# Output projection as three passes over high and low parts, with the weights split in the last mixer tile

**Trace summary.** How to read it: one execution, slowest core, us unless ns; L and a number is a source line. 1 busy time by engine, 2 the same in 40 slices (tenths; PEclk the granted TensorE clock), 3 DMA queues, 4 the chain that set the end, 5 groups by cost and what they waited for, 6 DMA issues and landing times.

```text
span 2455.0 us, 31386 instructions
## 1 busy us (share of the span) xinstructions
PE 2189.5 (89%) x9872; PEld 1639.3 (67%) x9873; DVE 1577.9 (64%) x1868; ACT 1204.3 (49%) x1490; POOL 956.9 (39%) x419
## 2 busy tenths in 40 slices
PE   6599999997995999999999999999999999999950
PEld 2356666664554777788788877887778787877840
DVE  1056666655456575687688756875667686756867
ACT  0022222222013475587688745874457675755830
POOL 0311111100123352375467533753335463533754
PEclk9799999997996999999999999999999999999985
DMA  9201111113365596799799966996668796967948
GB/s 341 83 9 52 51 51 51 43 43 132 135 212 177 189 319 196 247 369 331 260 362 382 344 214 231 368 341 214 214 211 318 260 355 219 318 206 245 370 147 307
DMA packets 254056, 547.31 MB, mean 223 GB/s; under 512 B 17100, under 2 KB 17532, under 8 KB 252872
## 3 DMA queue, kind: packets, MB, share of 16 engines
q1 hardware_dynamic: 231656, 478.91, 56.0%
q0 software_dynamic: 15200, 42.84, 5.4%
q10 hardware_dynamic: 7168, 25.17, 2.6%
HBM read 504.85 MB, written 42.02 MB: 223 GB/s over the span
## 4 chain that ended last, share of the span: by engine, by line
PE 75%; DVE 14%; DMA 4%; issue 3%; ACT 2%; POOL 2%; SPq 1%; DVEq 0%; POOLq 0%; ACTq 0%
PE pj L2106 14%; PE pj L2107 13%; PE pj L2108 13%; PE pj L1741 6%; DVE w_lo L1544 5%; PE pj L1903 3%; PE pj L2099 2%; PE gb L2112 2%; PE gb L2111 2%; PE sa L2112 2%; PE sa L2111 2%; DMA rows<-rows_dram,slot_main 2%; PE pj L1721 1%; PE pj L1748 1%; DVE ada_late L1318 1%
## 5 line engine op out<-in xcount | busy, mean ns | idle before, releaser
L700 POOL TENSOR_TENSOR w_lo<-raw,w_hi 128x2048 fp32r<-128x2048 f32 x128 | 643.0, 5037 | 598.1 <-ACT w_hi L944 598.1
L944 ACT CAST w_hi<-raw 128x2048 fp32r<-128x2048 f32 x384 | 720.9, 1912 | 1.6
L1544 DVE TENSOR_TENSOR w_lo<-raw,w_hi 128x2048 fp32r<-128x2048 f32 x256 | 632.6, 2523 | 2.5 <-ACT w_hi L944 0.6
L2106 PE MATMUL pj<-w_hi,xT 128*128 128x512 f32 x1024 | 407.7, 398 | 0.0
L2107 PE MATMUL pj<-w_hi,xT 128*128 128x512 f32 x1024 | 403.3, 394 | 0.0
L2108 PE MATMUL pj<-w_lo,xT 128*128 128x512 f32 x1024 | 402.6, 393 | 0.0
L2106 PEld LDWEIGHTS pj<-w_hi,xT 128*128 128x128 f32 x1024 | 195.2, 191 | 47.3 <-issue 6.4
L2108 PEld LDWEIGHTS pj<-w_lo,xT 128*128 128x128 f32 x1024 | 194.8, 190 | 41.5
L2107 PEld LDWEIGHTS pj<-w_hi,xT 128*128 128x128 f32 x1024 | 195.2, 191 | 40.3
L2106 PE MATMUL pj<-w_hi,actT 128*128 128x512 f32 x512 | 203.0, 396 | 14.4 <-DVE actT L1613 10.0
L1741 PE MATMUL pj<-w_in_sb,hT 128*128 128x512 f32 (+1 forms) x512 | 210.4, 564 | 0.9 <-DVE hT L1147 0.9
(11 more groups left out here) (340 smaller groups left out, 3541.5 us busy)
## 6 DMA issues: line engine op xcount, KB each, us to landing
raw<-in_w_gate SPq DMA_DIRECT2D x128, 1024.0 KB, 7.2
raw<-in_w_up SPq DMA_DIRECT2D x128, 1024.0 KB, 7.3
raw<-in_w_down SPq DMA_DIRECT2D x128, 1024.0 KB, 5.2
rows_dram<-y_out ACTq DMA_DIRECT2D x32, 512.0 KB, 6.9
ada_late<-in_w_ada SPq DMA_DIRECT2D x7, 2048.0 KB
ada<-in_w_ada SPq DMA_DIRECT2D x5, 2048.0 KB
w_in_sb<-in_w_in SPq DMA_DIRECT2D x1, 9280.0 KB, 29.4
rows_dram<-rest_io ACTq DMA_DIRECT2D x32, 256.0 KB, 7.3
```

The lines of the kernel that those rows point to most:

```text
L700: nc.gpsimd.tensor_tensor(w_lo[ci][:], raw[ci][:], w_hi[ci % NHI][:].bitcast(F32), ALU.subtract).then_inc(lo_pool, 1)
L944: nc.scalar.copy(w_hi[ci % NHI][:], raw[ci][:]).then_inc(hi_ready, 1)
L1544: nc.vector.tensor_tensor(w_lo[ci][:], raw[ci][:], w_hi[ci % NHI][:].bitcast(F32), ALU.subtract).then_inc(lo_dve, 1)
L2106: nc.tensor.matmul(main[:], moved[:, k, 0, :], hi, start=False, stop=False)
```

**Old kernel.**

| what | value |
|---|---|
| median time | 2457.49 us |
| the profiled execution's own time | 2456.73 us, span 2455.0 us |
| TensorE products busy | 2189.5 us (89%) |
| VectorE / ScalarE / GpSimd busy | 1577.9 / 1204.3 / 956.9 us |
| low part on GpSimd, 128x2048 | 5037 ns |
| low part on VectorE, 128x2048 | 2523 ns |
| output projection, first and last start of a product | 580.4 and 727.9 us |
| `w_o` issued, and from issue to landing | 557.8 us, 12.9 us |

**Reference program.**

```python
y = jnp.concatenate([y_swa, y_gla], axis=-1) @ w_out[l]      # (1024, 1024) @ (1024, 1024)
x = x + g1 * y
h = rms_norm(x, norm2_g[l]) * (1.0 + sc2) + sh2
x = x + g2 * routed_experts(h, w_router[l], b_router[l], ...)
# in routed_experts
logits = (xt @ w_router + b_router).astype(jnp.float32)
top_vals, top_idx = lax.top_k(logits, TOP_K)
top_w = jax.nn.softmax(top_vals, axis=-1)
```

**Modification.**

`w_o` and the rows are each split into a high part (a cast to fp32r, on ScalarE) and a low part (the difference, on VectorE for the weights, on GpSimd for the rows), and each k takes three products: high rows by high weights, low by high, high by low. The weights are split in four pieces inside the last mixer tile. The buffers are laid out anew, so some writes now wait until all y rows are stored. The first three expert casts and the bias loads come behind the stage's end.

```diff
 
-        w_o = sb(mix, "w_o", [P, KT, D])
-        y_in = [sb(mix, f"y_in{i}", [P, KT, P]) for i in range(2)]
+        whole = ExitStack()
+        w_o = sb(whole, "w_o", [P, KT, D])
+        whole.close()
+        wo_low = sb(mix, "wo_low", [P, KT, D], F32R)
+        wo_high = sb(mix, "wo_high", [P, KT, D], F32R)
+        whole = ExitStack()
+        y_in = [sb(whole, f"y_in{i}", [P, KT, P]) for i in range(2)]
+        whole.close()
+        y_low = [sb(mix, f"y_low{i}", [P, KT, P], F32R) for i in range(2)]
         x_res = [sb(mix, f"x_res{i}", [P, D]) for i in range(2)]
+        y_high = [sb(mix, "y_high0", [P, KT, P], F32R)]
+        w_r = sb(mix, "w_r", [P, KT, NE])
+        br_wide = sb(mix, "br_wide", [P, NE])
+        n2_wide = sb(mix, "n2_wide", [P, D])
+        y_high.append(sb(mix, "y_high1", [P, KT, P], F32R))
         h2 = [sb(mix, f"h2_{i}", [P, D]) for i in range(2)]
         h2T = sb(mix, "h2T", [P, KT, P])
-        w_r = sb(mix, "w_r", [P, KT, NE])
-        n2_wide = sb(mix, "n2_wide", [P, D])
-        br_wide = sb(mix, "br_wide", [P, NE])
         ss2 = sb(mix, "ss2", [P, 2])
...
+        wo_hi, wo_lo, y_hi, y_lo, split_base = hT_lo, hT_hi, sq_squared, skv_squared, NT
+        wo_loaded, wo_base = x_loaded, 16 * NT
...
-            sp.dma_start(w_o[:], a["w_out"][0].rearrange("(k p) n -> p k n", p=P)).then_inc(rt_loaded, 16)
+            sp.dma_start(w_o[:], a["w_out"][0].rearrange("(k p) n -> p k n", p=P)).then_inc(wo_loaded, 16)
             sp.dma_start(w_r[:], a["w_router"][0].rearrange("(k p) e -> p k e", p=P)).then_inc(rt_loaded, 16)
             sp.dma_start(br_wide[:], a["b_router"].broadcast_to([P, NE])).then_inc(rt_loaded, 16)
+            sp.wait_ge(sc_filled, NT)
             sp.dma_start(n2_wide[:], a["norm2_g"].broadcast_to([P, D])).then_inc(rt_loaded, 16)
...
                 load_w(0, 0, ci)
+            for s in range(2):
+                store_c(NT - 2 + s, s)
+
+            sp.wait_ge(slots_ready, 1)
+            for s in range(2):
+                sp.wait_ge(c_stored[s], 16 * NT)
             for j, name in enumerate(("b_gate", "b_up", "b_down")):
                 for group in range(4):
                     sp.dma_start(b_raw[group * NE:(group + 1) * NE, j, :],
                                  a[name][0][:, (group // 2) * WCOLS:(group // 2 + 1) * WCOLS]).then_inc(bias_loaded, 16)
-            for s in range(2):
-                store_c(NT - 2 + s, s)
-
-            sp.wait_ge(slots_ready, 1)
-            for s in range(2):
-                sp.wait_ge(c_stored[s], 16 * NT)
             for ci in range(NW // 2, NW):
                 load_w(0, 0, ci)
             with sp.Fori(1, NE) as b:
...
 
+            def low_y(t, s):
+
+                pool.wait_ge(y_hi, split_base + t + 1)
+                nc.gpsimd.tensor_tensor(y_low[s][:], y_in[s][:], y_high[s][:].bitcast(F32), ALU.subtract).then_inc(y_lo, 1)
+
             norm_in(0)
             rq_pow(0)
             norm_in(1)
@@ -639,7 +656,9 @@
                 ro_pow(m)
             rq_pow(NT - 1)
             ro_pow(NT - 2)
+            low_y(0, 0)
             ro_pow(NT - 1)
+            low_y(1, 1)
 
 
             def r2_pow(t):
@@ -651,6 +670,7 @@
...
             nc.gpsimd.memset(zero_i[:], 0).then_inc(table_zero, 1)
             pool.wait_ge(table_zero, 1)
             table = slot_dram.rearrange("(p n) a -> p (n a)", p=P)
...
                 r2_pow(t)
+                low_y(t + 2, t)
             for t in range(2, NT):
                 r2_pow(t)
                 place(t - 2)
+                if t + 2 < NT:
+                    low_y(t + 2, t % 2)
             for t in range(NT - 2, NT):
                 place(t)
             pool.wait_ge(table_written, 16 + 16 * NT * TOPK)
...
 
+            def high_out(piece):
+
+                if piece == 0:
+                    act.wait_ge(wo_loaded, wo_base + 16)
+                half, ks = piece // 2, slice(piece % 2 * KH, piece % 2 * KH + KH)
+                cols = slice(half * 512, (half + 1) * 512)
+                nc.scalar.copy(wo_high[:, ks, cols], w_o[:, ks, cols]).then_inc(wo_hi, 1)
+
+            def high_y(t, s):
+
+                act.wait_ge(yx_loaded[s], (t - s) * 16 + 32)
+                nc.scalar.copy(y_high[s][:], y_in[s][:]).then_inc(y_hi, 1)
+
             def mixer_tile(m, more_tiles, more_x, first=False):
                 n = m + 1
                 if more_tiles:
@@ -876,13 +912,21 @@
                 if more_x:
                     square_x(n + 1)
                 take_pT(m)
+                if not more_tiles:
+                    high_out(0)
+                    high_out(1)
                 if more_tiles:
                     square_k(n)
                 take_pv(m)
                 factors(m, 0)
+                if not more_tiles:
+                    high_y(0, 0)
                 if more_tiles:
                     take_q(n)
                 factors(m, 1)
+                if not more_tiles:
+                    high_out(2)
+                    high_out(3)
                 if more_tiles:
                     take_gqk(n)
                 take_kg(m)
...
             take_yT(NT - 1)
+            high_y(1, 1)
 
 
             def square_x1(t, s):
@@ -918,14 +963,18 @@
                 act.wait_ge(top_ready, t + 1)
                 nc.scalar.activation(tope[:], topf[:], ACT.Exp, accum_out=tops[:, 0:1]).then_inc(tope_ready, 1)
 
+            act.wait_ge(y_stored, 16 * NT)
             square_x1(0, 0)
+            high_y(2, 0)
             square_x1(1, 1)
+            high_y(3, 1)
             take_h2T(0)
             exp_top(0)
             with act.Fori(1, NT // 2 - 1) as i:
                 for s in range(2):
                     square_x1(i * 2 + s, s)
                     take_h2T(i * 2 + s - 1)
+                    high_y(i * 2 + s + 2, s)
                     exp_top(i * 2 + s - 1)
             square_x1(NT - 2, 0)
             take_h2T(NT - 3)
@@ -943,9 +992,12 @@
                 wait(act, chunk_done, b * NCH + ci - NHI + 1)
                 nc.scalar.copy(w_hi[ci % NHI][:], raw[ci][:]).then_inc(hi_ready, 1)
 
+            act.wait_ge(slots_ready, 2)
+            act.wait_ge(table_cleared, 16)
+            for s in range(2):
+                act.wait_ge(c_stored[s], 16 * NT)
             for ci in range(EARLY_HI):
                 high_part(0, ci)
-            act.wait_ge(slots_ready, 2)
 
             def x_high(b, q):
 
...
 
+            def low_out(piece):
+
+                dve.wait_ge(wo_hi, split_base + piece + 1)
+                half, ks = piece // 2, slice(piece % 2 * KH, piece % 2 * KH + KH)
+                cols = slice(half * 512, (half + 1) * 512)
+                nc.vector.tensor_tensor(wo_low[:, ks, cols], w_o[:, ks, cols], wo_high[:, ks, cols].bitcast(F32),
+                                        ALU.subtract).then_inc(wo_lo, 1)
+
             def mixer_tile(m, more_tiles):
                 n = m + 1
                 if more_tiles:
@@ -1332,10 +1392,14 @@
                 if more_tiles:
                     heads_squared(n)
                 take_pT(m)
+                if not more_tiles:
+                    low_out(0)
                 if more_tiles:
                     keys_squared(n)
                     normed_qk(n)
                 take_pv(m)
+                if not more_tiles:
+                    low_out(1)
                 if more_tiles:
                     take_v(n)
                 decayed(m, 0)
@@ -1343,11 +1407,15 @@
                 if more_tiles:
                     take_qk(n)
                 decayed(m, 1)
+                if not more_tiles:
+                    low_out(2)
                 if more_tiles:
                     late_product(m)
                 for hd in range(GH):
                     scores_within(m, hd)
                 state_mid(m)
+                if not more_tiles:
+                    low_out(3)
                 state_end(m)
                 normed_o(m)
                 if more_tiles:
...
             dve.wait_ge(mod_taken[0], EARLY_TAKEN[0] + NT - 1)
-            dve.wait_ge(rt_loaded, 64)
-            nc.vector.memset(prior[:, 0, :], 0.0)
+            dve.wait_ge(rt_loaded, 48)
             nc.vector.tensor_copy(token_i[:], cst("token"))
             nc.vector.scalar_tensor_tensor(gs2, gs2, 1.0, n2_wide[:], ALU.add, ALU.mult).then_inc(init_ready, 1)
             dve.wait_ge(init_ready, 4)
@@ -1448,6 +1515,9 @@
             residual(1, 1)
             take_h2T(0)
             norm_out(1, 1)
+            dve.wait_ge(y_stored, 16 * NT)
+            nc.vector.memset(prior[:, 0, :], 0.0).then_inc(init_ready, 1)
+            dve.wait_ge(init_ready, 5)
             choose(0)
             with dve.Fori(1, NT // 2 - 1) as i:
                 for s in range(2):
...
                 bank = ((pj0, pj1), (pj2, sa))[s][half]
+                cols = slice(half * 512, (half + 1) * 512)
+                if half == 0:
+                    pe.wait_ge(y_hi, split_base + t + 1)
```

(18 more changed lines are left out.)

**Effect.** Run time went up by 1.7%.

The changed kernel takes 2498.55 us (median of 4 runs, 2498.02 to 2498.8) against 2457.97 us of the kernel before: ratio 1.0168, 95% interval 1.0155 to 1.018, 41 us slower. The forecast was 2489 us in a range of 2474 to 2504. The profiled execution took 2498.43 us, its span is 2496.7 us, 41.7 us more than before.

The account below looks back on a forecast made before the run. The prediction took one chain of residuals through load, cast, exponential and choice, not TensorE, to bound the projection: 2457.5 + 25 (chain) + 4 (start of experts) + 2 (bias loads, clock), about 2489 us, range 2474 to 2504.

Parts of the forecast that it names:

- residual additions that form one chain: Output projection: each residual waits for load, cast, exponential and choice, some 21 us a tile for 16.9; last residual 25 us later.
- a later start of the experts: Start of the experts: three casts begin when slots are known, ahead of the bias cast; VectorE's subtractions end about 4 us later.
- late bias loads and a lower clock: Late bias loads, and a lower clock in a stage with gaps, may add 2 us.
- TensorE's saving is real but is not the limit: Output projection: half a tile takes 5.5 us for 6.96, 23 us over eight tiles if TensorE stayed the limit; it doesn't.
- The other side of the forecast: Output projection: rows land well before the residual waiting on them, TensorE stays the limit, about 2439 us; faster had chance 0.06.
- A chain with 21 us from one residual addition to the next: Output projection, each link: 18.1 us to the landing, 1.0 of cast, about 2 of exponential and choice, for 16.9 a tile.
- The start of the stage: Residual 1 stays near 627 us, residual 2 slips from 644 to about 656; last mixer tile's splits cost about TensorE's saving.
- The last tile: End of the projection: one tile of products brings the residual from 740 us at tile 6 to about 753 at tile 7.
- the forecast 753: Last tile of the projection: residual 7 comes at about 753 us, against 728.55 before, 25 us later.

**Why the prediction was right, and which terms were mis-sized.**

The prediction was 2489 us, in a range of 2474 to 2504: 25 us for residual additions that form one chain, 4 us for a later start of the experts, 2 us for late bias loads and a lower clock. Measured were 2498.55 us. In the trace the three terms came to 32.9, 4.7 and 4.0 us.

The main cause of the 41 us: ScalarE's casts for the rows two tiles ahead stand in its order before the exponential that the choice of experts needs, and VectorE's next residual stands behind that choice. ScalarE waited 58.9 us for rows to land, and the residual addition of the last tile started at 761.43 us for 728.55. With only that wait put into the kernel before, and nothing cast, it took 2477.44 us, 20 us more; with only the order put right in the changed kernel it took 2471.95 us, 26.6 us less. The other 14.8 us were the new work at the start of the stage, which left the last residual addition 8.9 us late, and what came at the experts.

- TensorE's saving is real but is not the limit: right. Products of high and low parts start 0.23 us apart. The kernel before already had a loop, from one residual over store and load to the products two tiles on, as long as its two tiles of products, and the cast and subtraction were added to that loop. With the order right, two tiles still took 33.8 us, as before. Only with the rows also loaded as soon as the products before them were done did TensorE stay busy (78.5 of 80 us), residuals follow every 14.6 us for 16.9, and the kernel reach 2453.34 us, 3.8 us faster than before. The other side of the forecast, 2439 us if the rows land early, put TensorE's saving at 23 us over eight tiles. With the rows early 14.3 us were saved from the residual of tile 1 to that of tile 7 (86.75 us for 101.08), tiles 0 and 1 lost 5.2 us where they were to save 6 (632.66 us for 627.47), and 4.5 us were lost at the experts for the 4 forecast.
- A chain with 21 us from one residual addition to the next (18.1 to the landing of the rows, 1 of cast, 2 of exponential and choice): right in the sum, (745.43 - 660.70) / 4 = 21.2 us, by two errors that cancel. From residual to landing took 15.2 to 16.2 us, not 18.1: the store of the normed rows landed after 2.60 us, where the one link that was read before had 4.59. From there to the next residual took 5.3 to 5.6 us, not 3: in the choice, VectorE's cast of 4 elements a row took 2.15 us where it had 0.17, because GpSimd's subtraction of the low part started 0.2 us ahead of it (677.06 and 677.28 us, ending at 679.40 and 679.43). With that subtraction held back until the choice was done, the cast took 0.17 us each time and the kernel 2491.79 us, 6.8 us less. The Trainium skill, SBUF — State Buffer, section "Who interferes with whom", says that GpSimd and VectorE share a pair of ports which the first to issue holds for its whole instruction, and that VectorE's casts and copies can enter a mode that needs it; the trace agrees, as the cast ended 0.03 us after the subtraction that was issued ahead of it.
- The start of the stage, "residual 1 stays near 627 us, the splits cost what TensorE saves": mis-sized. The residual addition of tile 0 came 2.4 us later, the delay that the last mixer tile, with the splits in it, had at its last squares (607.59 us for 605.17). That of tile 1 came 4.0 us later (631.51 us), since the products of tile 1 now wait for a cast and a subtraction (1.05 and 3.18 us) after the last mixer rows. That of tile 2 started at 660.70 us, not 656: TensorE stood 5.5 us before the router of tile 0, and then ran it in 3.62 us where it takes 1.70 at full clock, and the next products 0.43 us apart; the granted clock of 640 to 660 us was 0.74.
- The last tile, 13 us from the residual of tile 6 to that of tile 7: it took 16.0 us, as its products could only start after TensorE had waited for the choice of tile 4 (745.43 to 761.43 us; the granted clock of 724 to 745 us was 0.88). The last residual came 8.4 us after the forecast 753: 4.7 of tile 2, 0.7 of the four links, 3.0 of the last tile.
- The start of the experts, 4 us: 4.7 us in the first subtractions, right there. But the later casts and bias loads alone, put into the kernel before, came to 5.9 us at the first subtractions and 1.0 us in the whole (ratio 1.0003, 0.9993 to 1.0013, so no difference clear of noise): half or more was given back in the next experts. Why nothing is seen to be given back in the changed kernel stays open.
- "Late bias loads and a lower clock may add 2 us": here the changed kernel lost 4.0 us that were not foreseen, TensorE's wait ahead of the second expert's first product, 6.9 us for 2.9. It was 6.7 to 6.9 us in every kernel with the new code of the projection, whatever the order of its stage, and 2.9 us with the late start alone. TensorE ran 128 instructions more, and the queue q8, which carries instructions, shows two transfers in 881 to 893 us where the kernel before has one in 843 to 851 us; a link is plausible and was not tested. What the lower clock cost is not separated: the granted clock from 640 us to the last residual was 0.86 for 1.00, and slower products are a part of the 4.7 and 3.0 us above.

**What to carry to other kernels.**

An engine runs its work in order, so a prefetch-like step (wait for a load, then cast) must stand behind everything that the current tile still needs from that engine, not ahead of it. Before a product is made shorter, measure the loop of store, load and conversion that feeds it: if that loop is already as long as the products, the load has to be uncoupled first, or the gain goes into waiting. And a conversion given to an idle GpSimd can still stretch tiny VectorE steps in a chain; place it where VectorE has slack.

**What was not expected of the hardware.**

A 128x4 cast on VectorE took 2.15 us while GpSimd subtracted two 128x1024 tensors in SBUF (2.33 us), and 0.17 us when it did not; in the kernel with the early rows the same fell on an addition of 128x32, 1.85 us for 0.19. A late start of 5.9 us at the first expert cost 1.0 us at the end, within the noise. A wait of TensorE that no semaphore explains was 2.9 to 3.3 us in the kernels with the old projection and 6.7 to 6.9 us in those with code added far ahead of it; the cause is open.
